# Differential attention with the gates' projection between its units, latents first in the input projection

## The diff under test

- Projection: the three latent groups come first, and the gates are no longer among the groups. The ten blocks of the latents are turned in three parts (4, 4 and 2 blocks), the first and second ahead of and inside groups, in one set of banks, while the groups of that stretch use the other set; TensorE waits for each split block only where a matmul reads it.
- Gates: they are computed inside differential attention. Each head h has one chunk of gate weights (256 columns, all 8 contraction tiles), which makes two gate blocks in banks 5 and 7, two contraction tiles at a time behind the scores of each unit. ScalarE applies tanh of half the argument, GpSimd stores the block, and the merge multiplies by (1 + tanh), the factor 0.5 being put in the split of the merged rows.
- Bank 5 being taken, differential attention turns all its maps through bank 4. The sums of squares go to four columns of bank 6, where the values are summed too, and a new VectorE copy takes them out for each head.
- Differential attention has raw and split buffers of its own, and the first latent head borrows them. Its 8 heads are written out and are no loop any more.

```diff
--- before.py
+++ after.py
 def groups_of_projection():
 
     g = []
+    for c in range(0, C_W, 512):
+        g.append(dict(w="w_in", col=C_COL + c, kt=KD, src="h", kind="latent", row=c, n=min(512, C_W - c)))
     for n in range(2 * QK_W // 512):
         g.append(dict(w="w_in", col=512 * n, kt=KD, src="h", kind="rope_da", dst="qkT", row=512 * n, n=512))
     for n in range(QK_W // 512):
         g.append(dict(w="w_in", col=2 * QK_W + 512 * n, kt=KD, src="h", kind="rows", dst="va", row=512 * n, n=512))
-    for c in range(0, C_W, 512):
-        g.append(dict(w="w_in", col=C_COL + c, kt=KD, src="h", kind="latent", row=c, n=min(512, C_W - c)))
-    for n in range(2 * D // 512):
-        g.append(dict(w="w_in", col=G_COL + 512 * n, kt=KD, src="h", kind="gate", dst="gT", row=512 * n, n=512))
     for n in range(2):
...
+def groups_of_gates():
+
+    return [dict(w="w_in", col=G_COL + 2 * P * n, kt=KD, src="h", kind="gate", row=2 * P * n, n=2 * P) for n in range(HEADS)]
...
+        per = KD if g["kind"] == "gate" else 4 if g["kt"] % 4 == 0 else 3
...
+    krows = at("krows", 204, [P, NT, P])
+    daq_raw = at("daq_raw", 119, [P, SEQ])
+    dak_raw = at("dak_raw", 121, [P, SEQ])
+    dav_raw = at("dav_raw", 123, [P, NT, P])
+    daq, dak = [[[at(f"da{n}{s}{i}", kb + 4 * i + 2 * (s == "lo"), [P, SEQ], F32R) for s in ("hi", "lo")] for i in range(2)]
+                for n, kb in (("q", 125), ("k", 133))]
+    dav = [[at(f"dav{s}{i}", 141 + 4 * i + 2 * (s == "lo"), [P, NT, P], F32R) for s in ("hi", "lo")] for i in range(2)]
+    gout = [at(f"gout{i}", 193 + 2 * i, [P, SEQ]) for i in range(2)]
...
-    r_raw = at("r_raw", 77, [P, SEQ])
+    r_raw = at("r_raw", 197, [P, SEQ])
...
+        TURNS = {LATE - 1: range(0, 4), LATE: range(4, 8), LATE + 2: range(8, NCT + 1)}
+        TSET = LATE % 2
+
+        def set_of(j):
+            return (j + 1) % 2 if LATE <= j < NPG else j % 2
+
+        def turn_bank(f):
+            return 4 * TSET + f % 4
...
+        def pe_turn_latents(pe, j):
+
+            pe.wait_ge(c_ready, NT + 1)
+            pe.wait_ge(set_free[TSET], used_before["c", j])
+            for f in TURNS[j]:
+                for t in range(NT):
+                    src = cbuf[:, t, f * P:(f + 1) * P] if f < NCT else krows[:, t, :]
+                    mm = nc.tensor.transpose(ps[:, turn_bank(f), t * P:(t + 1) * P], src, ident[:])
+                mm.then_inc(turned, 1)
...
+                if n == g["chunks"][0] and j in TURNS and j != LATE:
+                    pe_turn_latents(pe, j)
...
+            k.turn_banks = 1 if name == "da" else 2
+            k.raws = [daq_raw, dak_raw] if name == "da" else [q_raw, k_raw, r_raw]
+            k.parts = [daq, dak] if name == "da" else [qs, ks, rs]
+            k.v_raw, k.vs = (dav_raw, dav) if name == "da" else (v_raw, vs)
...
+                if kd is da:
+                    sp.wait_ge(chunk_used, GCH)
+                else:
                     sp.wait_ge(da.v_lo, HEADS)
-                sp.dma_start(v_raw[:], values[0]).then_inc(kd.v_in, 16)
-
-            if first_only:
-                sp.wait_ge(chunk_used, PG[LATE]["chunks"][0])
+                sp.dma_start(v_rows(kd, 0)[:], values[0]).then_inc(kd.v_in, 16)
+
+            if kd is da:
+                sp.wait_ge(c_lo, NCT + 1)
                 for s in range(2):
                     sp.wait_ge(stored[s], 16 * 3)
                 first_head()
+                for h in range(1, HEADS):
+                    sp.wait_ge(da.hi, da.loads * h)
+                    sp.wait_ge(da.lo, da.loads * h)
+                    for dst, src in qk_of(h):
+                        sp.dma_start(dst, src).then_inc(da.qk_in, 16)
+                    sp.wait_ge(da.v_lo, h)
+                    sp.dma_start(dav_raw[:], values[h]).then_inc(da.v_in, 16)
+                    sp_chunk(sp, GCH + RAW + h - 1)
+                sp_chunk(sp, GCH + RAW + HEADS - 1)
                 return
...
+        def lent(kd, h):
+            return kd is ml and isinstance(h, int) and h == 0
+
+        def raws(kd, h):
+            return [daq_raw, dak_raw, r_raw] if lent(kd, h) else kd.raws
+
+        def parts(kd, h, p):
+            return [daq[0], dak[0], rs[0]] if lent(kd, h) else [b[p] for b in kd.parts]
+
+        def v_rows(kd, h):
+            return dav_raw if lent(kd, h) else kd.v_raw
+
+        def v_part(kd, h, p):
+            return dav[0] if lent(kd, h) else kd.vs[p]
...
+            def store_gate(f):
+                pool.wait_ge(gate_out, f + 1)
+                pool.dma_start(gT_d[f * P:(f + 1) * P, :], gout[f % 2][:]).then_inc(gate_stored[f % 2], 16)
...
+            if kd is da:
+                if T:
+                    pe.wait_ge(da.map_lo, T)
+            elif first and t == 0:
+                pe.wait_ge(da.map_lo, NT * HEADS)
+            elif first and t == 1:
+                pe.wait_ge(gate_out, 2 * HEADS - 1)
+            else:
+                pe.wait_ge(ml.map_lo, T - 1)
             for k in range(NT):
-                mm = nc.tensor.transpose(ps[:, 4 + t % 2, k * P:(k + 1) * P], amap[:, t % 2, k * P:(k + 1) * P],
+                mm = nc.tensor.transpose(ps[:, 4 + t % kd.turn_banks, k * P:(k + 1) * P], amap[:, t % 2, k * P:(k + 1) * P],
                                          ident[:])
...
-                mm = nc.tensor.matmul(ps[:, 7, bass.ds(NT * h + t, 1)], osq[:, t * P:(t + 1) * P], onec[:, 0:1],
-                                      start=True, stop=True)
+                mm = nc.tensor.matmul(ps[:, 6, t:t + 1], osq[:, t * P:(t + 1) * P], onec[:, 0:1], start=True, stop=True)
...
+            def gate(h, i, k0):
+
+                n = GCH + h
+                if k0 == 0:
+                    pe.wait_ge(lo_done, n + 1)
+                    if h:
+                        pe.wait_ge(gate_out, 2 * h + i - 1)
+                wh, wl = [b[:].rearrange("p (k c) -> p k c", k=KD) for b in pair_of(n)]
+                o = ps[:, 5 + 2 * i, :]
+                for k in (k0, k0 + 1):
+                    w_h, w_l = wh[:, k, i * P:(i + 1) * P], wl[:, k, i * P:(i + 1) * P]
+                    nc.tensor.matmul(o, w_h, hT_hi[:, k, :], start=k == 0, stop=False)
+                    nc.tensor.matmul(o, w_h, hT_lo[:, k, :], start=False, stop=False)
+                    mm = nc.tensor.matmul(o, w_l, hT_hi[:, k, :], start=False, stop=k == KD - 1)
+                if k0 == KD - 2:
+                    mm.then_inc(gate_made if i == 0 else chunk_used, 1)
 
             def one_da(h, p, first):
+                def gates(u):
+                    if first:
+                        gate(h, 1, 2 * u)
+                    else:
+                        gate(h, u // 2, 4 * (u % 2))
+                        gate(h, u // 2, 4 * (u % 2) + 2)
+
+                if first:
+                    for k in range(0, KD, 2):
+                        gate(h, 0, k)
                 pe_scores(pe, da, h, p, 0, first)
+                gates(0)
                 if not first:
                     pe_turn(pe, da, h - 1, 2, False)
                     pe_values(pe, da, h - 1, 1 - p, 0, is1(h))
                 pe_scores(pe, da, h, p, 1, first)
+                gates(1)
                 if not first:
                     pe_turn(pe, da, h - 1, 3, False)
                 pe_scores(pe, da, h, p, 2, first)
+                gates(2)
                 pe_turn(pe, da, h, 0, first)
                 if not first:
                     pe_values(pe, da, h - 1, 1 - p, 1, is1(h))
                 pe_scores(pe, da, h, p, 3, first)
+                gates(3)
...
+            def open_gate(f):
+                if f % 2:
+                    act.wait_ge(chunk_used, GCH + f // 2 + 1)
+                else:
+                    act.wait_ge(gate_made, f // 2 + 1)
+                if f >= 2:
+                    act.wait_ge(gate_stored[f % 2], 16 * (f // 2))
+                nc.scalar.activation(gout[f % 2][:], ps[:, 5 + 2 * (f % 2), :], ACT.Tanh,
+                                     bias=cols[:, BG + f:BG + f + 1], scale=0.5).then_inc(gate_out, 1)
...
                     act_map(act, da, h - 1, 2, is1(h))
+                    open_gate(2 * h - 1)
+                act_exp(act, da, h, 0, first)
+                act_v(act, da, h, p)
+                if h < HEADS - 1:
+                    act_split(act, GCH + h + 1)
                 if first:
+                    open_gate(0)
                     for s in range(2):
                         act.wait_ge(stored[s], 16 * ((len(STORES) - s + 1) // 2))
-                act_exp(act, da, h, 0, first)
-                act_v(act, da, h, p)
                 act_term(act, h, 0, first)
...
+        def dve_squares(dve, h):
+
+            dve.wait_ge(squared, h + 1)
+            nc.vector.tensor_copy(msr[:, NT * h:NT * (h + 1)], ps[:, 6, 0:NT]).then_inc(sq_taken, 1)
...
-                    link(nc.vector.tensor_tensor(mtmp[:], bank_set(s), gstage[:], ALU.mult))
```

(86 more changed lines are left out.)

167 lines of the change are left out of this document (97 added, 70 removed).

## The computation

```python
h = rms_norm(x, g_mix)                       # 512 x 1024
z = h @ w_in                                 # one projection, split by columns
z_qa, z_ka, z_va, z_cq, z_ckv, z_kr, z_g = split(z, [1024, 1024, 1024, 768, 512, 64, 2048])
# A: 8 heads, two softmax maps per head (64 channels each), values of 128 channels
p = softmax(einsum('bqhmd,bkhmd->bhmqk', q_a, k_a) * 64 ** -0.5)
o_a = rms_norm(einsum('bhqk,bkhe->bqhe', p[:, :, 0] - lam * p[:, :, 1], v_a), g_subln) * (1 - lam_init)
# B: latent attention, 8 heads: q, k and v from normed latents
q = rms_norm(z_cq, g_q) @ w_uq               # 768 -> 8 x (128 + 64)
kv = rms_norm(z_ckv, g_kv) @ w_ukv           # 512 -> 8 x (128 + 128)
o_b = softmax((q_nope @ k_nope + rope(q_rope) @ rope(z_kr)) * 192 ** -0.5) @ v
gates = sigmoid(z_g + b_gates)               # 2048 columns: one gate of 1024 for each branch
merged = gates[0] * (o_a @ w_o_diff) + gates[1] * (o_b @ w_o_mla)
x = x + merged @ w_out
x = x + moe_ffn(rms_norm(x, g_ffn))          # top 4 of 32 experts, clamped SwiGLU
out = rms_norm(x, g_final)
```

## The kernel as it stood

| | |
|---|---|
| time, median of 3 (lowest, highest) | 1996.8 us (1995.92, 1999.01) |
| the profiled execution: its time, and the span of its trace | 1999.97 us, 1998.1 us |
| busy: PE, DVE, ACT, POOL | 1862.7 (93%), 1444.1 (72%), 1196.0 (60%), 259.3 us (13%) |
| mean granted TensorE clock | 0.961 of full speed |
| HBM read, written | 495.84 MB, 42.63 MB |

### One profiled run, no edit

One profiled execution on the slowest core, in us unless ns is written; L12 is line 12 of the kernel. 1 busy time (PEld: TensorE's weight loads), 2 busy tenths in 40 slices (PEclk: granted clock), 3 DMA queues, 4 the chain that ended last, 5 costly groups with the idle time before them and its releaser, 6 DMA issues.

```text
span 1998.1 us, 25763 instructions
## 1 busy us (share of the span) xinstructions
PE 1862.7 (93%) x8871; PEld 1537.4 (77%) x8871; DVE 1444.1 (72%) x1121; ACT 1196.0 (60%) x1046; POOL 259.3 (13%) x253
## 2 busy tenths in 40 slices
PE   5999998988887999789999999999999999999993
PEld 4888886766676788668888888888888888888882
DVE  4221312338878644779999999999999999999992
ACT  3332423348855322457777777777777776777772
POOL 0000000012244100421121111101001010100101
PEclk9999998988888999789999999999999999999997
DMA  5333343631222344479999999999999999999993
GB/s 194 127 127 131 106 147 75 204 132 53 69 63 69 142 174 175 160 274 401 389 392 385 395 387 391 390 385 387 381 389 374 392 380 382 384 379 388 375 357 116
DMA packets 184418, 530.67 MB, mean 266 GB/s; under 512 B 21761, under 2 KB 45860, under 8 KB 184374
## 3 DMA queue, kind: packets, MB, share of 16 engines
q1 hardware_dynamic: 169494, 485.13, 64.3%
q0 software_dynamic: 14880, 44.95, 8.1%
HBM read 495.84 MB, written 42.63 MB: 269 GB/s over the span
## 4 chain that ended last, share of the span: by engine, by line
PE 53%; DMA 1%; ACT 1%; issue 1%; DVE 1%; POOL 0%; POOLq 0%; ACTq 0%; DVEq 0%
PE ps L1838 33%; PE ps L1841 17%; PE ps L1824 1%; PE ps L1816 1%; DMA raw<-in_w_down 1%; PE ps L1863 0%; ACT mwhi L1367 0%; DMA y_scratch<-ye,sidx 0%; ACT whi L1367 0%; DVE x L1631 0%; DMA x<-y_scratch 0%; DMA lists<-table_scratch 0%; ACT ye L1392 0%; DVE mwlo L1528 0%; POOL stat L1736 0%
## 5 line engine op out<-in xcount | busy, mean ns | idle before, releaser
L1528 DVE TENSOR_TENSOR wlo<-raw,whi 128x2048 fp32r<-128x2048 f32 x128 | 293.1, 2290 | 23.5 <-ACT whi L1367 22.9
L1528 DVE TENSOR_TENSOR mwlo<-mraw,mwhi 128x2048 fp32r<-128x2048 f32 x128 | 290.2, 2288 | 26.9 <-ACT mwhi L1367 25.0
L429 DVE TENSOR_TENSOR wlo<-raw,whi 128x2048 fp32r<-128x2048 f32 (+2 forms) x46 | 100.5, 2187 | 276.9 <-ACT whi L423 276.4
L1528 DVE TENSOR_TENSOR mwlo<-raw,mwhi 128x2048 fp32r<-128x2048 f32 x128 | 287.3, 2286 | 8.1 <-ACT mwhi L1367 6.3
L1367 ACT ACTIVATE mwhi<-mraw 128x2048 fp32r<-128x2048 f32 x128 | 242.9, 1913 | 80.2 <-DMA mraw<-in_w_down 39.4
L1367 ACT ACTIVATE whi<-raw 128x2048 fp32r<-128x2048 f32 x128 | 245.4, 1918 | 53.2 <-DMA raw<-in_w_down 27.7
L1367 ACT ACTIVATE mwhi<-raw 128x2048 fp32r<-128x2048 f32 x128 | 242.5, 1914 | 20.3 <-PE ps L1841 6.5
L1838 PE MATMUL ps<-mwhi,xT_hi 128*128 128x512 f32 x760 | 239.1, 396 | 7.6 <-DVE mwlo L1528 7.4
L423 ACT ACTIVATE whi<-raw 128x2048 fp32r<-128x2048 f32 (+2 forms) x46 | 84.1, 1833 | 260.2 <-PE ps L470 147.0
L1838 PE MATMUL ps<-mwlo,xT_hi 128*128 128x512 f32 x760 | 235.2, 391 | 0.0
L1841 PE MATMUL ps<-mwhi,xT_lo 128*128 128x512 f32 x760 | 235.2, 391 | 0.0
(11 more groups left out here) (316 smaller groups left out, 3771.2 us busy)
## 6 DMA issues: line engine op xcount, KB each, us to landing
raw<-in_w_up SPq DMA_DIRECT2D x126, 1024.0 KB, 9.4
raw<-in_w_gate SPq DMA_DIRECT2D x66, 1024.0 KB, 11.6
mraw<-in_w_down SPq DMA_DIRECT2D x64, 1024.0 KB, 12.4
raw<-in_w_down SPq DMA_DIRECT2D x64, 1024.0 KB, 11.9
mraw<-in_w_gate SPq DMA_DIRECT2D x62, 1024.0 KB, 11.0
raw<-in_w_in SPq DMA_DIRECT2D x24, 1024.0 KB, 5.3
raw<-in_w_uq SPq DMA_DIRECT2D x18, 256.0 KB, 3.7
qkT_scratch<-ostage POOLq DMA_DIRECT2D x4, 1024.0 KB, 8.7
```

The source lines that it names most:

```text
L429: nc.vector.tensor_tensor(pair_of(n)[1][:, 0:per * w], raw[n % RAW][:, 0:per * w], pair_of(n)[0][:, 0:per * w].bitcast(F32), ALU.subtract) ...
L1528: nc.vector.tensor_tensor(mwlo[s][:], mraw[r][:], mwhi[s][:].bitcast(F32), ALU.subtract).then_inc(m_lo_done, 1)
```

## Measured

The edit saved 2.3% of the run time.

The changed kernel takes 1953.7 us (median of 4, 1950.1 to 1958.9) against 1997.9 us (1995.9 to 2000.9) before: a ratio of 0.977, 95% interval 0.976 to 0.979, or 44 us less. Its profiled execution took 1950.1 us, with a span of 1948.3 us, 49.8 us under that of before.

What follows compares the result with a forecast made beforehand. TensorE was taken to bound the projection, and a round through TensorE, VectorE and ScalarE differential attention. Gains of 27 (gates), 9 (latents' turn) and 3 us (seam) summed to 39, giving 1957 us, range 1938 to 1980.

Steps and rivals of the forecast that it cites:

- The main step: Gates moved from the TensorE-full projection into differential attention, where TensorE waits for combined maps: 27 us won.
- two sizes in it: The gates' matmuls in the projection at 80.6 us, and differential attention with them at about 176 us.
- one small term: Between projection and differential attention: 413 to 430 us, now filled by the first gate, gives about 3 us.
- one cost that was put at next to nothing: In differential attention and after: squares, stores and the merge add next to nothing.
- What the gates weigh: In the projection: 384 gate matmuls at 0.21 us each, 80.6 us taken out.
- Attention with the gates: Differential attention holding the gates takes about 176 us in place of 202.6: 27 us won.
- Neither ScalarE nor VectorE fills the stage: Differential attention with the gates: ScalarE gets 128 us and VectorE 113 us of work, neither filling it.
- The clock: TensorE's 95 us in differential attention at clock 0.80 contain clock loss; at full clock 76 to 95 us.
- The latents' turn: At 304 to 330 us, 17.8 us busy of 26; turned inside groups it gives back about 9 us.
- The seam into attention: At 413 to 430 us, between projection and differential attention; filled by the first gate, gives about 3 us.
- Latent attention: The stage after differential attention was to stay as it is, with no gain.
- The way to end slower: Differential attention keeps 27 us of waits, gates run at clock 0.80: stage 223 us, kernel about 2005; slower had chance 0.05.

## Review

### Why the prediction was right

The time forecast was 1957 us, from 39 us of gain; measured were 1953.7 us against 1997.9 before, 44 us of gain (ratio 0.977, interval 0.976 to 0.979). The main step held, two sizes in it were off, one small term was not there, and one cost that was put at next to nothing was there and hidden.

**The main cause.** The gates' 384 matmuls cost 87 us in a projection in which TensorE was full (busy 87.0 of 87 us). Between the units of differential attention they run for the greater part in time in which TensorE would have waited: attention took 116.1 us without them before and takes 168.1 us with them now, 35 us less than the two apart. In the traces 22 of these 35 us are idle time of TensorE (26.4 of 116 us before, 4.3 of 168 now; its waits for combined maps fell from 20.7 us to 2.6), and 13 are busy time (89.6 + 87 before, 163.7 now), as the granted clock rose from 0.82 to 0.99. With all of the gates' matmuls but 16 left out the changed kernel took 1934.1 us, with half of them 1934.0, with all of them 1953.7: half are free, and all cost 20 us. Issued in one piece of 10.9 us in each head they brought nothing: 1995.2 us, and the stretch took 202 us, 116 + 87. So with the same work it is the placing in small pieces behind each unit's scores that wins; a unit's round runs through TensorE, VectorE and ScalarE, and what stands ahead of its next step holds it up. The one place tried for the large piece was ahead of the turn of a map, and ScalarE's waits for turned maps grew from 24.3 to 50.1 us; a large piece elsewhere was not tried.

**What the gates weigh.** The prediction said 0.21 us for a matmul and 80.6 us, by counting 239 matmuls in a full window of 50 us. That window also held 32 turns of 128 columns, which are short. The starts of the gates' own matmuls give 86.4 us for 128 triples, 0.227 us each and 87 us in all. This step was mis-sized by 6 us.

**Attention with the gates.** It was said to take about 176 us in place of 202.6, 27 us won; 168.1 in place of 203.1 was measured, 35 us won. The mechanism was right. That 202.6 came so close is luck: the gates were 6 us too light, and the window of 122 us taken for differential attention was 6 us too long, as it reached 7 us into latent attention. TensorE's work with the gates was put at 157 to 176 us, of which 76 to 95 were its own, and the upper end was taken, in which the clock loss of before stays. But the clock rose to 0.99: with 163.7 us busy and 87 of them gates, its own work is about 77 us, the low end. And hardly any waits were left: 4.3 us behind the first gate.

**Neither ScalarE nor VectorE fills the stage.** Their loads came as forecast: 122.5 us for ScalarE (128 forecast) and 116.3 us for VectorE (113). What was missed is that the new work did make the round longer. Without the gates' matmuls the changed attention takes 145 us, 29 more than before; cutting ScalarE's busy time by 17 us and VectorE's by 19 brought it to 135 us and the kernel 10 us down, from 1934.1 to 1923.8 us. The other 19 us stay open: one bank for all turns, the new copy of the squares and the order of waits were not tried apart. The prediction had squares, stores and the merge add next to nothing; with the gates' matmuls left out TensorE waits 6.3 us for the squares' copy alone, and in the changed kernel not at all in that stretch. TensorE's 164 us cover this longer round, so it cost nothing in the end.

**The clock.** The prediction counted the clock of 0.80 as time that might be won back, and with all the gates in place it was: at 0.99 TensorE was busy 13 us less than for the two stages apart. A higher clock did not shorten the stage where TensorE had slack, though. With the gates' matmuls left out it was 0.80 and with half of them 0.96, and both took 145 us and the same total. These two runs differ in TensorE's work as well, so the clock's own effect is not shown apart.

**The latents' turn.** Forecast were 9 us. The seam from the last matmuls on the normed input to the first on the latents went from 15.7 to 2.9 us in the trace, while the turning itself now stands inside groups, and with the turn put back in one piece the kernel took 1964.2 us, 10.5 more. The step was right and a little small.

**The seam into attention.** Forecast were 3 us; there were none. The first gate starts 3.5 us after the projection's last matmul did, 3.1 of them a wait for ScalarE; before, the first scores came 2.5 us behind it.

**Latent attention.** It was to stay as it is, and became 2.8 us shorter in the trace (121.4 to 118.6). That is no gain to count on: in the six variants of the changed kernel, none of which changes its own work, it took 122.3 to 125.4 us, and no run took this apart. The parts read from the two traces add up to 50 us, as those two executions lie further apart than the medians; the gain is 44.

**The way to end slower.** It was to be 2005 us, if the waits stayed as long beside the gates. The kernel with the gates in one piece for each head is what comes nearest: waits remain, the clock is 0.90, and the time is 1995.2 us. What keeps the changed kernel from it is the placing of 2.7 us of gates (12 matmuls) behind each unit's scores, and the function. With sigmoid in place of tanh 30 table loads of 1.28 us came into the stretch and the kernel took 1975.9 us, 22 more. The Trainium skill's page "ScalarE: Activation LUTs" (section "Table sets: the hidden batching unit") says that exp and tanh lie in one table set and sigmoid in another. The traces agree: beside exp, tanh had no load in the stretch, and sigmoid had 15, with 15 more for exp behind them.

### What to carry to other kernels

Where a stage hangs on a round through three engines, look for independent matmuls in a stage that TensorE fills, and put them between the units in small pieces behind every unit (2.7 us each here); the same work in one lump of 10.9 us, at the one place tried, gave nothing here. Size it by three numbers: TensorE's own work with these guest matmuls at full clock (here 164 us), the round with the guests' share on the other engines (145 us), and the round as it was (116 us). The longer of the first two was close to the time here (168 us with all guests, 145 with half or almost none), and the gain is what the round as it was and the guests took apart, less that. The first half of the guests was free. Choose a function for the guests that lies in the table already loaded, and take a matmul's price from starts of that very line, since a window's count mixes shapes.

### What the runs showed of the hardware

- A higher granted clock did not go with a shorter stretch where TensorE had slack: 0.80 with 16 of the gates' matmuls and 0.96 with 192 gave the same 145 us. The 176 matmuls more, 40 us at 0.227, added only 28.4 us of busy time.
- A matmul of 512 columns with its weight load starts 0.227 us after the one ahead of it at a granted clock of 1.00 (the gates in the projection of the kernel before). Behind the seam's 3.1 us of idle the second and third gate matmuls start 0.43 us apart, which fits the level of 1.2 GHz. The timeline of the changed kernel there (start, duration):

```profile
328.91 0.79 PE L831 MATMUL ps<-hT_hi,whi 128*128 128x512 f32 x1 [3.11 <-ACTq L2153]
329.50 0.63 PE L832 MATMUL ps<-hT_lo,whi 128*128 128x512 f32 x1
329.93 0.63 PE L833 MATMUL ps<-hT_hi,wlo 128*128 128x512 f32 x1
```

- A table load shows as 1.28 us of ScalarE; 30 of them cost 20 us of the stretch, so about half of their 38.4 us was hidden: ScalarE's idle time in the stretch fell from 45.5 to 26.6 us.
